# Gated tiles of the width-31 convolution: written into the convolution's buffers instead of to DRAM and back

## The diff under test

The store of a gated tile to DRAM and its load into the convolution's buffer are gone for 31 of the 32 tiles. The instruction of VectorE that makes u writes it straight into ub[n % 2], behind a halo that VectorE writes too: in the first half from the small product, in the second from sq, where the last 15 columns of each tile of the first half are kept. Job CA - 1 (the last of the first half) still goes through DRAM. Since a vg block may now write only when the job two before has left its buffer, and must come before its own job begins, the order of the blocks is searched for under these bounds (vg_range, placed), and the jobs' windows begin at J0, J1 in place of S0, S1. Two LayerNorm temporaries move from sq to lnr[0] and lnr[1]. The next-but-one block's first eviction into ob waits for v_glu instead of for the store. Left out of the diff below: the declarations of semaphores, and the uses of lnr that mirror the two shown.

```diff
@@ -38,26 +38,72 @@
         first = {"zz": 0, "bz": CA, "vg": NZ, "cx": NZ + CA, "out": NWIN}[kind]
         return (kind, p, i, first + i)
 
-    def mixed(p, groups, over, lead):
-
-        out, c = [], 0
-        for grp in groups:
-            while c < CA and lead + c * over // CA <= len(out):
-                out.append(block("vg", p, c))
-                c += 1
-            out += grp
-        assert c == CA
-        return out
+    NJ = 2 * CA
+    NE = (CONV_B + 1) // 2
+    NOPS = CONV_B + 3 + NE + 1
+    J0, J1, J2 = 4 * (CA + 2) + 2, 4 * (NWIN + 6) + 2, 4 * 2 * NWIN
+    taps = {}
+    job_first, job_done = {}, {}
+    for half, (lo, hi) in enumerate(((J0, J1), (J1, J2))):
+        shut = ((NWIN - 1, 3), (NWIN, 0), (2 * NWIN - 1, 3))
+        wins = [divmod(w, 4) for w in range(lo, hi) if divmod(w, 4) not in shut]
+        for w, key in enumerate(wins):
+            taps[key] = []
+            for t in range(w * CA * NOPS // len(wins), (w + 1) * CA * NOPS // len(wins)):
+                n, k = half * CA + t // NOPS, t % NOPS
+                taps[key].append((n, k))
+                if k == 0:
+                    job_first[n] = key
+                if k == NOPS - 1:
+                    job_done[n] = key[0] + 1
+    done_job = {b: n for n, b in job_done.items()}
+
+
+    def vg_range(n):
+
+        if n == CA - 1:
+            return NWIN - 1, NWIN - 1
+        b, k = job_first[n]
+        hi = b - 1 if k >= 2 else b - 2
+        if n < CA:
+            return max(CA + 1, job_done[n - 2] if n >= 2 else 0), min(hi, NWIN - 2)
+        return max(NWIN, job_done[n - 2]), hi
+
+    def placed(p, start, end, pairs, ones):
+
+        ranges = [vg_range(p * CA + c) for c in range(CA)]
+        dead = set()
+
+        def go(b, c, i, k):
+            if b == end:
+                return [] if (c, i, k) == (CA, len(pairs), len(ones)) else None
+            if (b, c, i, k) in dead or b > end or (c < CA and b > ranges[c][1]):
+                return None
+            one_first = k < i - 3 if p else k * len(pairs) <= i * len(ones)
+            for kind in ["vg"] + (["one", "pair"] if one_first else ["pair", "one"]):
+                if kind == "vg" and c < CA and b >= ranges[c][0]:
+                    here, rest = [block("vg", p, c)], go(b + 1, c + 1, i, k)
+                elif kind == "pair" and i < len(pairs):
+                    here, rest = pairs[i], go(b + 2, c, i + 1, k)
+                elif kind == "one" and k < len(ones):
+                    here, rest = [ones[k]], go(b + 1, c, i, k + 1)
+                else:
+                    continue
+                if rest is not None:
+                    return here + rest
+            dead.add((b, c, i, k))
+            return None
+
+        return go(start, 0, 0, 0)
 
     fixed = []
     for k in range(CA // 2):
         fixed += [block("zz", 0, k), block("bz", 0, k)]
     fixed.append(block("zz", 0, CA // 2))
-    groups0 = [[block("cx", 0, k)] + ([block("zz", 0, k)] if k >= RZ else []) for k in range(CA)]
-    groups1 = [[block("cx", 1, k), block("zz", 1, k)]
-               + ([block("bz", 1, k - 3)] if 3 <= k < 3 + CA // 2 else []) for k in range(CA)]
-    mix0 = fixed + mixed(0, groups0, NWIN - len(fixed), 0)
-    mix1 = mixed(1, groups1, NWIN - NWIN // 14 - 6, 4)
+    mix0 = fixed + placed(0, len(fixed), NWIN, [[block("cx", 0, k), block("zz", 0, k)] for k in range(RZ, CA)],
+                          [block("cx", 0, k) for k in range(RZ)])
+    mix1 = placed(1, NWIN, 2 * NWIN, [[block("cx", 1, k), block("zz", 1, k)] for k in range(CA)],
+                  [block("bz", 1, k) for k in range(CA // 2)])
     assert len(mix0) == NWIN and len(mix1) == NWIN
     blocks = mix0 + mix1 + [block("out", 0, i) for i in range(NOUT)] + [block("out", 1, i) for i in range(NOUT)]
     NB = len(blocks)
...
@@ -94,32 +140,19 @@
             halo_store[b] = len(halo_store) + 1
 
 
-    NJ = 2 * CA
-    NE = (CONV_B + 1) // 2
-    NOPS = CONV_B + 3 + NE + 1
-    S0 = CA + 4
-    S1 = phase_start[1] + NWIN // 7
-    taps = {}
-    job_first, job_done = {}, {}
-    for half, (lo, hi) in enumerate(((S0, S1), (S1, 2 * NWIN))):
-        shut = ((phase_start[1] - 1, 3), (phase_start[1], 0), (2 * NWIN - 1, 3))
-        wins = [(b, k) for b in range(lo, hi) for k in range(4) if (b, k) not in shut]
-        for w, key in enumerate(wins):
-            taps[key] = []
-            for t in range(w * CA * NOPS // len(wins), (w + 1) * CA * NOPS // len(wins)):
-                n, k = half * CA + t // NOPS, t % NOPS
-                taps[key].append((n, k))
-                if k == 0:
-                    job_first[n] = key[0]
-                if k == NOPS - 1:
-                    job_done[n] = key[0] + 1
-    done_job = {b: n for n, b in job_done.items()}
+    def by_dram(p, c):
+
+        return p == 0 and c == CA - 1
+
     load_u_at = {}
     for n in range(NJ):
         p, c = divmod(n, CA)
-        b = max(at[("vg", p, c)] + 1, job_done[n - 2] if n >= 2 else 0)
-        assert b < job_first[n]
-        load_u_at.setdefault(b, []).append(n)
+        vb = at[("vg", p, c)]
+        if by_dram(p, c):
+            load_u_at.setdefault(max(vb + 1, job_done[n - 2]), []).append(n)
+            assert max(vb + 1, job_done[n - 2]) < job_first[n][0]
+        else:
+            assert job_first[n] >= (vb + 1, 2) and (n < 2 or vb >= job_done[n - 2])
 
 
     HS = CA + 1
...
@@ -184,7 +217,7 @@
     raw_d = nc.dram_tensor("raw_d", [2 * NZ, 128, 2, T], F32).ap()
     co_d = nc.dram_tensor("co_d", [2 * CA, 128, T], F32).ap()
     v_d = nc.dram_tensor("v_d", [2 * CA, 128, T], F32).ap()
-    u_d = nc.dram_tensor("u_d", [CA, 128, 2, HH + 2 * H], F32).ap()
+    u_d = nc.dram_tensor("u_d", [128, 2, HH + H], F32).ap()
     pl_d = nc.dram_tensor("pl_d", [3, 4, 128, KP * H], BF16).ap()
     zr_d = nc.dram_tensor("zr_d", [KC // 2, 128, 2, T], F32).ap()
     zt_d = nc.dram_tensor("zt_d", [KC // 2, 128, 2, T], F32).ap()
...
@@ -315,6 +348,26 @@
 
             return bass.AP(ub[n % 2], 0, [[2 * XW, 128], [XW, 2], [1, H]])
 
+        def u_main(n):
+            return bass.AP(ub[n % 2], TH, [[2 * XW, 128], [XW, 2], [1, H]])
+        def u_halo(n):
+            return bass.AP(ub[n % 2], 0, [[2 * XW, 128], [XW, 2], [1, TH]])
+        def u_last(n):
+            return bass.AP(ub[n % 2], H, [[2 * XW, 128], [XW, 2], [1, TH]])
+        def quad_last(s):
+            return bass.AP(ob[s], quad_at("12") + H - TH, [[4 * (H + 1), 128], [H + 1, 2], [1, TH]])
+        def u_kept(c):
+            return bass.AP(sq, c * 2 * TH, [[H, 128], [TH, 2], [1, TH]])
         def conv_half(n, hf):
             return ub[n % 2][:, hf * XW:hf * XW + H]
 
...
@@ -384,6 +437,8 @@
                 n_bz[b] = len(n_bz) + 1
             if kind == "cx" and direct(p, i):
                 assert blocks[b + 1][:3] == ("zz", p, i)
+            elif kind == "vg" and not by_dram(p, i):
+                pass
             else:
                 stores[b % 2] += 1
                 n_so[b] = stores[b % 2]
...
@@ -557,7 +607,7 @@
                     if b == LN[p]:
                         e.wait_ge(a_vq, 2 * p + 1)
                         e.wait_ge(a_me, 4 * p + 1)
-                        ones(sq[:], psO)
+                        ones(lnr[0], psO)
 
                 e.wait_ge(a_z1, b + 1)
                 e.wait_ge(d_w[s][3], 16 * (b // 2 + 1))
...
@@ -640,11 +690,6 @@
                     if b == LN[p]:
                         e.wait_ge(p_one, ONE_LN[p] + k + 1)
                         dst = (lnm[0], lnr[0], lnm[1], lnr[1])[k]
-                        if p == 1 and k == 0:
-                            e.wait_ge(v_y, NY)
-                        if p == 0 and k == 0:
-                            e.wait_ge(d_hst[0], 16 * (KC // 2))
-                            e.wait_ge(d_hst[1], 16 * (KC // 2))
                         e.activation(out=dst, in_=psO[:], func=AF.Copy, scale=1.0 / WA).then_inc(a_me, 1)
 
             def zsquare(b, t):
@@ -733,6 +778,8 @@
                     e.wait_ge(v_prep, KP)
                 elif b - 2 in n_so:
                     e.wait_ge(d_so[s], 16 * n_so[b - 2])
+                elif blocks[b - 2][0] == "vg":
+                    e.wait_ge(v_glu, n_glu[b - 2])
                 else:
                     e.wait_ge(v_zc, n_zz[b - 1])
                 if b >= 2 and blocks[b - 2][0] == "cx":
@@ -744,7 +791,12 @@
                 for pp in range(2):
                     if b == LN[pp]:
                         e.wait_ge(v_stat, CA * (pp + 1))
-                        e.activation(out=sq[:], in_=psV[0][:], func=AF.Copy).then_inc(a_vq, 1)
+                        if pp == 0:
+                            e.wait_ge(d_hst[0], 16 * (KC // 2))
+                            e.wait_ge(d_hst[1], 16 * (KC // 2))
+                        else:
+                            e.wait_ge(v_y, NY)
+                        e.activation(out=lnr[0], in_=psV[0][:], func=AF.Copy).then_inc(a_vq, 1)
                 if b == phase_start[3] + 1:
```

(68 more changed lines are left out.)

## The program it belongs to

```python
D_MODEL, BATCH, SEQ, DEPTH, CONV_A, CONV_B = 4096, 4, 4096, 1, 3, 31   # W_A = W_B = 2048

mod = silu(c) @ w_ada[l] + b_ada[l]
shift, scale, gate = jnp.split(mod, 3, axis=-1)
h = _rmsnorm(x, norm_g[l]) * (1.0 + scale[:, None, :]) + shift[:, None, :]
proj = jnp.einsum("bsd,de->bse", h, w_in[l])
a_b, a_c, a_x, a_z, b_v, b_g, b_z = jnp.split(proj, SPLITS, axis=-1)

y_a = a_b * _causal_depthwise_conv(a_c * a_x, conv_a_w[l]) * jax.nn.silu(a_z)

u = b_v * jax.nn.sigmoid(b_g)                      # the gated tiles
u = _causal_depthwise_conv(u, conv_b_w[l]) + conv_b_b[l]
y_b = jax.nn.silu(_layernorm(u, ln_b_g[l], ln_b_b[l])) * jax.nn.silu(b_z)

y = jnp.concatenate([y_a, y_b], axis=-1)
x = x + gate[:, None, :] * jnp.einsum("bse,ed->bsd", y, w_out[l])
return _rmsnorm(x, final_g)
```

## The kernel as it stood

| | |
|---|---|
| time, median of 2 runs | 4298.57 us (4292.7 to 4304.44) |
| profiled execution: its time | 4287.67 us |
| profiled execution: span of its slowest core (core 5) | 4286.1 us |
| spans of the 8 cores | 4247.8 to 4286.1 us |
| busy, core 5: TensorE matmul | 3746.9 us, 87% |
| busy: VectorE | 3034.2 us, 71% |
| busy: ScalarE | 826.6 us, 19% |
| moved by the DMA engines | 769.40 MB, 180 GB/s |

### Profiler output for the unedited kernel

The page is one execution under the profiler, slowest core; times in us unless marked ns, Lnnn a source line. Parts: engine busy times, 40 slices in busy tenths (PEclk is TensorE's granted clock), DMA queues, the critical chain, the costliest instruction groups (busy, mean ns, idle before and its releaser), DMA issues.

```text
span 4286.1 us, 66708 instructions; the slowest of 8 cores (4247.8 to 4286.1 us)
## 1 busy us (share of the span) xinstructions
PE 3746.9 (87%) x22818; PEld 1768.2 (41%) x22818; DVE 3034.2 (71%) x4106; ACT 826.6 (19%) x1237; POOL 406.0 (9%) x772
## 2 busy tenths in 40 slices
PE   0119999999999999999999999999999998889881
PEld 0014444444444444444444444444444443334330
DVE  1462222389999999898887888898999666655455
ACT  1201111122221111111221222222221222221110
POOL 1011111000000000011111111100000000000000
PEclk9999999999999999999999999999999999999995
DMA  9799999766667877679898999877767899999988
GB/s 186 166 170 174 182 184 185 159 154 158 153 129 147 177 169 172 164 134 170 170 174 165 178 174 173 160 150 153 151 127 180 200 231 231 231 217 222 240 229 294
DMA packets 298396, 769.40 MB, mean 180 GB/s; under 512 B 34768, under 2 KB 84048, under 8 KB 298064
## 3 DMA queue, kind: packets, MB, share of 16 engines
q0 software_dynamic: 110592, 402.70, 57.4%
q1 hardware_dynamic: 162704, 337.27, 25.6%
q10 hardware_dynamic: 24768, 25.17, 1.9%
HBM read 1011.72 MB, written 155.98 MB: 272 GB/s over the span
## 4 chain that ended last, share of the span: by engine, by line
PE 59%; DMA 26%; DVE 6%; SPq 4%; issue 3%; ACT 0%; POOL 0%; ACTq 0%; DVEq 0%; POOLq 0%
PE psY L494 32%; PE psZ L494 15%; PE psX L494 10%; DMA aq<-w_ada 8%; DMA yu<-w_ada 5%; DMA zt_d<-ob 3%; SPq L1617 3%; DMA ub<-xT 3%; DMA outT<-yu 2%; PE psS L484 2%; DMA ops<-pl_d 1%; DMA ob<-xT 1%; DVE ops L857 1%; PE psS L465 1%; DMA zr_d<-ob 1%
## 5 line engine op out<-in xcount | busy, mean ns | idle before, releaser
L494 PE MATMUL psY<-ops,wq 128*128 128x512 bf16 x6912 | 1544.2, 380 | 21.3 <-ACT ob L761 8.1
L494 PEld LDWEIGHTS psY<-ops,wq 128*128 128x128 bf16 x6912 | 676.0, 98 | 845.7 <-issue 38.1
L892 DVE SCALAR_TENSOR_TENSOR acc<-ub,c_wB,acc 128x512 f32<-128x512 f32 (+1 forms) x928 | 630.6, 745 | 0.0
L494 PE MATMUL psY<-ops,tt 128*128 128x512 bf16 x2304 | 549.1, 394 | 66.9 <-ACT ob L742 66.9
L494 PE MATMUL psZ<-ops,tt 128*128 128x512 bf16 x2304 | 528.6, 383 | 18.2 <-DVE ops L1374 18.2
L494 PE MATMUL psX<-ops,wq 128*128 128x512 bf16 x2304 | 537.9, 388 | 0.0
L494 PE MATMUL psZ<-ops,wq 128*128 128x512 bf16 x2304 | 521.0, 379 | 0.3 <-DVE ops L1287 0.3
L1413 POOL DMA_DIRECT2D wq<-w_in x448 | 236.7, 529 | 2384.5 <-PE psZ L494 1136.5
L494 PEld LDWEIGHTS psY<-ops,tt 128*128 128x128 bf16 x2304 | 227.8, 101 | 352.2 <-issue 111.0
L494 PEld LDWEIGHTS psZ<-ops,tt 128*128 128x128 bf16 x2304 | 227.0, 99 | 297.8 <-issue 31.8
L494 PEld LDWEIGHTS psZ<-ops,wq 128*128 128x128 bf16 x2304 | 225.2, 98 | 273.3 <-issue 2.8
(11 more groups left out here) (174 smaller groups left out, 2639.8 us busy)
## 6 DMA issues: line engine op xcount, KB each, us to landing
wq<-w_in POOLq DMA_DIRECT2D x448, 512.0 KB, 7.6
wq<-w_out POOLq DMA_DIRECT2D x128, 512.0 KB, 11.6
yu<-w_ada POOLq DMA_DIRECT2D x102, 512.0 KB, 19.0
aq<-w_ada POOLq DMA_DIRECT2D x90, 512.0 KB, 9.8
yu<-xT SPq DMA_DIRECT2D x64, 512.0 KB, 7.7
raw_d<-ob SPq DMA_DIRECT2D x25, 1024.0 KB, 19.5
ops<-pl_d ACTq DMA_DIRECT2D x12, 2048.0 KB, 17.8
yu<-raw_d SPq DMA_DIRECT2D x84, 256.0 KB, 5.7
```

The source lines that it names most:

```text
L494: ins = e.matmul(out[:, 0:H], lhsT=weights[j], rhs=op(j, r), start=(start and j == 0), stop=(stop and j == KP - 1), skip_group_check=True)
L892: ins = e.scalar_tensor_tensor(out=out, in0=src, scalar=tap(k), in1=out, op0=ALU.mult, op1=ALU.add)
```

## Expected

TensorE was taken to set the pace between about 760 and 3290 us. From 4298.6 us, minus 7 for gate weight waits, plus 1 for the order, came 4292.6 us; prediction 4292 us, 8 times in 10 between 4274 and 4309 us.

## Timing with the edit

Change in run time: -0.45%.

| | before | after |
|---|---|---|
| time, median | 4293.4 us (27 runs) | 4271.02 us (28 runs) |
| ratio | | 0.9955, 95% interval 0.9939 to 0.9970 |
| profiled execution: time, span of its slowest core | 4287.67, 4286.1 us | 4270.36, 4268.8 us |
| mean of its 8 spans | 4266.2 us | 4248.7 us |
| blocks 0 to 55 (first eviction to first eviction), mean of 8 cores | 1491.4 us | 1491.3 us |

The change is faster by 0.45%, some 19 us (the ratio rests on undisturbed runs, the medians on all, which is why they differ by 22 us). On the mean of the cores the saving is 17.5 us, and the 32 blocks from 56 to 87 alone save 17.7 us. Nearly all gate weights are loaded in these (blocks 58 to 89).

A forecast was written before the change was run, and what follows sets the result against it.

The forecast's parts named there:

- TensorE sets the pace; most of the freed transfers were not waited for: 760 to 3290 us: TensorE busy 2476.65 of 2530 us, so removing some 34 of 402 MB frees engines mostly not waited for.
- The gate weights' waits give back 7 us: From 1800 us: TensorE's 39.1 us of waits for gate weights through aq shrink by twice 8%, gaining 6 to 7 us.
- VectorE's small copies and the new order cost 1 us: Gated tiles and block order: about 48 small VectorE instructions, 5 us mostly in slack; 1 us charged for the changed order.
- the strongest risk: VectorE's dearer blocks side by side: TensorE waits 2 us in each of 44 blocks, about 4385 us; slower by over 2%: 0.03.

## Review

### Why the prediction was right, and which term was too small

**The cause.** The gated tiles' trip through DRAM cost time in one place only: while the gate weights are loaded into their single buffer (blocks 56 to 87 of 144), the trip's bytes delayed these loads, and TensorE waited for them. With the trip gone these 32 blocks took 873.9 in place of 891.6 us, and the whole kernel 0.45% less (ratio 0.9955, 0.9939 to 0.9970). With nearly all gate loads left out of both kernels the change gained nothing: the old data path took 0.9840 of the time of the kernel before (0.9819 to 0.9861), the new one 0.9850 (0.9829 to 0.9871), and those blocks 838.3 against 838.7 us. With three times the trip's bytes put into this stage alone, as stores that nobody waits for, the blocks took 932.0 us.

**The number.** The forecast was 6 us less in all, 4292 us, with a range of 4274 to 4309 us. The ratio makes 4279.2 us of the 4298.57 us that the forecast started from, which is in the range; but the gain is 19 us, three times the one forecast. The median of the changed kernel, 4271.02 us, lies 3 us below the range, where that of the kernel before was 4293.4 us.

**"TensorE sets the pace; most of the freed transfers were not waited for."** Right. Outside the stage in which the gate weights are loaded, the input projection took as long as before: 1491.3 against 1491.4 us for blocks 0 to 55, 588.3 against 587.6 us for blocks 88 to 111.

**"The gate weights' waits give back 7 us."** The place was right and the size too small; this is the term that was mis-sized. It took twice the removed share of the bytes (8%) off the waits. Measured on the mean of 8 cores, the waits fell from 37.7 to 26.4 us, by 30%, which is 11.3 us. TensorE was ready for a load 9.5 us after its issue, on the mean of all loads of 8 cores, in both kernels. The loads took 8.81 us to land on the mean before and 8.66 us after, and the slowest tenth over 10.9 and over 10.6 us. TensorE pays only the excess over the lead, so the waits move by a larger share than the traffic.

**What the sum left out.** The clock, for which the prediction has no term. In the stage of the gate weights the granted clock was 0.97 to 0.98 on core 3 before and 0.98 to 1.00 after, and with the gate loads left out it was 1.00 there from 2100 us on. The time lost to the 1.2 GHz level in blocks 56 to 87 fell from 17.9 to 12.6 us, another 5.3 us. A forecast from the wait rows alone misses this: each microsecond of such waits taken away came with about half a microsecond of clock on top (5.3 to 11.3), and with six stores of 496 KB added for each of the gated tiles of this stage it was 23.9 us of clock to 34.0 us of waits. The two do not move together in every run: with two such stores for each tile of the whole kernel the gate waits were 31.7 us, 6 us less than before the change, and the clock lost was 19.4 us, 1.5 us more.

**"VectorE's small copies and the new order cost 1 us."** Nearly right. With the new order alone, the trip kept, the kernel was no faster (1.0027, 1.0003 to 1.0051), and blocks 16 to 55 took 3.2 us more; in the changed kernel they took 2.1 us more. TensorE's waits for ScalarE's evictions moved: they were 3.1 us in blocks 0 to 39 and none in 40 to 55 before, and none and 4.9 us after (mean of 8 cores). That ScalarE in turn was held up by VectorE is likely but not shown for these waits. The loss that was named as the strongest risk, 2 us in each of 44 blocks because VectorE has only 2.4% of slack, didn't come: it stayed 2 us in all.

**What stays open.** With the traffic put back as two stores of 496 KB for each tile, waited for by nobody, the kernel took 0.9977 of the time before (0.9963 to 0.9992), and blocks 56 to 87 took 887.3 us. That is three quarters of the stage's gain given back, and half of the whole gain. Measured against the new order with the real trip kept (1.0027, and 893.7 us in those blocks) the shortfall is larger. The stores stand for a trip that was one half loads into SBUF and was waited for; either may be the rest, and neither was tried. The gate loads took as long to land beside these stores (8.84 us on the mean) as beside the real trip (8.81 us), which speaks against the first. Stage times of single executions also scatter: two kernels with the same traffic in this stage took 873.9 and 867.0 us there.

Open too is where the gain ends. With three times the trip's volume added everywhere but in the stage of the gate weights, the kernel took 1.0031 of the time before (1.0003 to 1.0058): traffic costs elsewhere too when there is enough of it. That the trip's own volume cost nothing there is seen only from the unchanged times of those blocks and from the two kernels without the gate loads.

**How the queues share.** The gate waits follow the volume beside them: 26.4 us in the changed kernel, 31.7 us with plain stores of the trip's volume added and 56.3 us with three times as many in this stage. The Trainium skill, page "DMA: Bandwidth & Descriptors", section "Queues, rings and completion order", says that each DMA engine takes turns between the queues it has work for, packet by packet. That may be why stores on the queue of SyncE delay loads issued by GpSimd. By that rule the waits should grow with the stores, and the traces agree; how the packets take turns no view here shows.

### What to carry to other kernels

Transfers that nobody waits for are not free where another transfer has a lead about as long as its own duration: look for the single-buffered load, compare its lead with the spread of its landing times and not with their median, and price removed traffic by the excess, not by its share of the bytes. Add the granted clock of the stretch to the sum when TensorE's waits recur in every block. To find out whether a removed transfer mattered through one consumer, take away that consumer from both kernels. If they then take the same time, and the trace shows that no other wait went with it, the gain came by that path.

### What the runs showed of the hardware

Short waits came with a lower clock. With 37.7 us of waits for the gate weights, in 21 to 26 gaps on each core, none longer than 5.6 us, TensorE lost 17.9 us to the 1.2 GHz level in blocks 56 to 87, and 4.5 us there when all but one of the loads were left out.

The median landing time hid most of the effect. Over the gate loads of all 8 cores it was 8.7 us before, 8.6 us after and 9.0 us with three times the trip's volume of stores in the stage. The slowest tenth took over 10.9, 10.6 and 12.5 us, and TensorE's waits for the gate loads between 1800 and 2700 us were 37.7, 26.4 and 56.3 us.

Three stores of 496 KB at a time, issued ahead of another store in the same queue, cost up to 21.6 us of ScalarE's time in one wait for that store's landing, although nothing read their data. Without them the longest such wait was 1.9 us in the same stretch.
